# Routing by a threshold over 64 rows, and a last expert whose up matrix comes by column halves

**Profile.** The page is one execution under the profiler, slowest core; times in us unless marked ns, Lnnn a source line. Parts: engine busy times, 40 slices in busy tenths (PEclk is TensorE's granted clock), DMA queues, the critical chain, the costliest instruction groups (busy, mean ns, idle before and its releaser), DMA issues.

```text
span 1996.2 us, 20611 instructions
## 1 busy us (share of the span) xinstructions
PE 1888.0 (95%) x8724; PEld 1146.8 (57%) x8724; DVE 732.0 (37%) x1193; ACT 517.6 (26%) x819; POOL 68.8 (3%) x60
## 2 busy tenths in 40 slices
PE   8999999999999999999996999999889898988998
PEld 6788888888887888866773333333333332332332
DVE  6544444333456764776354111111111110111112
ACT  5444322222345343277622000000000000000002
POOL 2000000000014001100010000000000000000000
PEclk9999999999999999999998999999999999999999
DMA  5221323222323242211375999999999999999996
GB/s 187 85 85 64 117 96 102 98 96 95 106 89 106 74 135 99 64 64 43 131 316 242 424 429 433 432 433 434 431 432 431 434 433 431 433 430 435 430 429 288
DMA packets 48602, 504.84 MB, mean 253 GB/s; under 512 B 6336, under 2 KB 7232, under 8 KB 30336
## 3 DMA queue, kind: packets, MB, share of 16 engines
q1 hardware_dynamic: 47792, 502.49, 61.7%
q10 hardware_dynamic: 720, 1.06, 0.1%
HBM read 499.32 MB, written 4.19 MB: 252 GB/s over the span
## 4 chain that ended last, share of the span: by engine, by line
PE 65%; DMA 22%; issue 7%; DVE 3%; ACT 2%; POOL 1%; SPq 0%; ACTq 0%; DVEq 0%; POOLq 0%
PE ps L2014 34%; DMA ring_a<-in_experts_in 21%; PE ps L2352 12%; PE ps L2363 6%; PE ps L1956 4%; PE ps L2313 2%; PE ps L2335 2%; PE ps L2374 1%; POOL xacc L747 1%; PE ps L2387 1%; POOL gbl L781 0%; DVE d_lo L1228 0%; DMA x_in<-in_xT_in 0%; PE ps L2134 0%; PE ps L2117 0%
## 5 line engine op out<-in xcount | busy, mean ns | idle before, releaser
L2352 PE MATMUL ps<-ring_a,xe 128*64 128x512 f32 x1504 | 340.9, 606 | 46.6 <-DMA ring_a<-in_experts_in 45.7
L2352 PEld LDWEIGHTS ps<-ring_a,xe 128*64 128x64 f32 x1504 | 108.7, 139 | 274.6 <-issue 226.1
L1228 DVE TENSOR_TENSOR d_lo<-d_raw,d_hi 128x1024 fp32r<-128x1024 f32 x166 | 208.2, 1264 | 124.0 <-ACT d_hi L810 123.3
L2014 PE MATMUL ps<-n_hi,d_hi 128*128 128x512 f32 x448 | 176.1, 393 | 1.5 <-DVE d_lo L1228 0.8
L2014 PE MATMUL ps<-n_hi,d_lo 128*128 128x512 f32 x448 | 174.5, 389 | 0.0
L2014 PE MATMUL ps<-n_lo,d_hi 128*128 128x512 f32 x448 | 174.3, 389 | 0.0
L1448 DVE TENSOR_TENSOR hid<-hid,ps 128x512 f32<-128x512 f32 x32 | 20.6, 684 | 418.8 <-PE ps L2352 418.8
L810 ACT ACTIVATE d_hi<-d_raw 128x1024 fp32r<-128x1024 f32 x166 | 170.8, 1049 | 8.0 <-DMA d_raw<-in_tiles_in 6.2
L2363 PE MATMUL ps<-ring_a,hidT 128*64 128x512 f32 x672 | 149.8, 595 | 6.9 <-ACT hidT L1188 3.5
L1873 DVE TENSOR_TENSOR acc<-acc,ps 128x1024 f32<-128x1024 f32 x56 | 64.6, 1216 | 247.2 <-PE ps L2335 247.2
L2352 PE MATMUL ps<-ring_b,xe 128*64 128x512 f32 x544 | 121.6, 594 | 4.0 <-DMA ring_b<-in_experts_in 4.0
(11 more groups left out here) (468 smaller groups left out, 2701.6 us busy)
## 6 DMA issues: line engine op xcount, KB each, us to landing
ring_a<-in_experts_in SPq DMA_DIRECT2D x56, 4096.0 KB, 42.3
ring_b<-in_experts_in SPq DMA_DIRECT2D x28, 3072.0 KB, 43.7
d_raw<-in_tiles_in SPq DMA_DIRECT2D x166, 512.0 KB, 3.3
ring_a<-in_experts_in SPq DMA_DIRECT2D x15, 2048.0 KB, 16.6
ring_a<-in_experts_in SPq DMA_DIRECT2D x26, 1024.0 KB, 11.3
ring_b<-in_experts_in SPq DMA_DIRECT2D x6, 2048.0 KB, 32.2
ring_b<-in_experts_in SPq DMA_DIRECT2D x6, 1024.0 KB, 11.2
x_in<-in_xT_in SPq DMA_DIRECT2D x4, 512.0 KB, 6.8
```

The source lines that it names most:

```text
L1228: dve.tensor_tensor(d_lo[:, n % SLOTS, :, :], d_raw[:, n % SLOTS, :, :], d_hi[:, n % SLOTS, :, :].bitcast(F32), ALU.subtract).then_inc(t_l ...
L2014: mm = pe.matmul(bank, lt[:, n, gr.k0 + k, :], rt[:, k, :], start=k == 0 and m == 0, stop=k == gr.nk - 1 and m == 2)
L2352: mm = pe.matmul(ps[half * CAP:(half + 1) * CAP, 2 * m + q, :], xe[:, k, :], slot(e, n)[:, (2 * q + half) * S:(2 * q + half + 1) * S], sta ...
```

**Starting point.**

| of the kernel before | |
|---|---|
| median of 3 runs | 1997.85 us (1997.81 to 1999.38) |
| profiled execution, its time / its span | 1998.34 us / 1996.2 us |
| TensorE, VectorE, ScalarE busy | 1888.0, 732.0, 517.6 us |
| last `out2` matmul ends, first token picks begin | 1061.2, 1085.0 us into the span |
| first matmul of expert 0 | 1094.3 us |
| last wait of TensorE for a weight slot ends | 1919.1 us |
| table load of ScalarE | 1.28 us |
| VectorE, sum or product of 128x512 with a PSUM operand | 0.69 us |

**Task.**

```python
def expert_choice_ffn(h, w_router, w_gate, w_up, w_down):
    B, S, _ = h.shape
    cap = EC_CAPACITY * S // N_EXPERTS
    aff = jax.nn.softmax(jnp.einsum('bsd,de->bse', h, w_router).astype(jnp.float32), axis=-1)
    g, idx = lax.top_k(aff.transpose(0, 2, 1), cap)
    bidx = jnp.arange(B)[:, None, None]
    xe = h[bidx, idx]
    hid = (jax.nn.silu(jnp.einsum('becd,edf->becf', xe, w_gate))
           * jnp.einsum('becd,edf->becf', xe, w_up))
    ye = jnp.einsum('becf,efd->becd', hid, w_down) * g[..., None].astype(h.dtype)
    return jnp.zeros_like(h).at[bidx, idx].add(ye)

h2 = rms_norm_2(x, norm_ffn_g[l])
x = x + expert_choice_ffn(h2, w_router[l], w_gate_e[l], w_up_e[l], w_down_e[l])
return rms_norm_2(x, norm_f_g)
```

**Change tried.** In the routing, the shares go to PSUM as 64 rows of 256 tokens (two rows for an expert, in two groups of 32 partitions); the two sorted lists of 64 are merged into the 64th largest share of the expert, and the chosen tokens and their places come from comparisons with it and from matmuls with a triangle of ones. The partial logits of the first seven feature rows are closed inside the last `out2` group, and the eighth is added by token. Six ring loads are asked for during `out2` instead of after it. In the last expert the up matrix comes by column halves, its last two slots are moved one by one, two of the four identity matmuls go ahead to the gate slots, and the other two become sums on VectorE. The list of names of the semaphore steps, which the diff also renames, is left out.

```diff
@@ -60,7 +60,7 @@
     while g < end:
         s = place_of(g)
         room = RING - LATE - s if RING_A <= s < RING - LATE else (RING_A - s) % RING
-        if g < RING + 8 or g >= end - 4:
+        if g < RING + 8 or g >= end - 4 or end - 10 <= g < end - 8:
             n = 1
         elif g < 2 * RING + 8 or g >= end - PER:
             n = min(2, room)
...
@@ -235,8 +235,8 @@
 NORMED = {("dq", 1): [0], ("dq", 2): [1, 2], ("dq", 3): [3, 4], ("dk", 0): [5, 6], ("dk", 1): [7]}
 
 
-ROUTE_SQUARES = {("out2", 1): [0], ("out2", 2): [1], ("out2", 3): [2], ("out2", 4): [3], ("out2", 6): [4, 5],
-                 ("out2", 7): [6, 7]}
+ROUTE_SQUARES = {("out2", 1): [0], ("out2", 2): [1], ("out2", 3): [2], ("out2", 4): [3], ("out2", 6): [4, 5, 6],
+                 ("out2", 7): [7]}
 
...
-        top8 = at("top8", [NE, 8], 193.875)
-        aw = at("aw", [NE, S], 202.5)
-        awm = at("awm", [NE, S], 194.5)
-        awc = at("awc", [NE, S], 196.5)
+        affp = at("affp", [P, 2, 2, 32], 199)
+        aw = at("aw", [64, S // 2], 199.5)
+        top = at("top", [64, CAP + 1], 200.5)
+        topb = at("topb", [32, CAP + 1], 201)
+        least = at("least", [NE, CAP + 1], 201.5)
+        thr = at("thr", [NE, 1], 201.875)
+        chosen = at("chosen", [P, 2, TT, NE], 194.5, F32R)
+        counted = at("counted", [P, 2, TT, NE], 195)
+        tri_r = at("tri_r", [P, P], 195.5, F32R)
+        ones_r = at("ones_r", [P, P], 196, F32R)
+        gsum = at("gsum", [P, NE], 196.5)
...
@@ -717,8 +727,10 @@
                 load1(n)
             sp.wait_ge(mb_dve.sem, mb_dve.count(f"lo{KD - 1}"))
             load_weights(5, RING_A)
-            stage_done(sp, "out2", 7)
-            load_weights(RING_A, RING - LATE)
+            for i, row in enumerate((2, 0, 1)):
+                stage_done(sp, "out2", 2 * i + 3)
+                load_weights(RING_A + row, RING_A + row + 1)
+                load_weights(RING_A + row + 3, RING_A + row + 4)
             sp.wait_ge(t_pe.sem, t_pe.count("x3"))
             load_weights(RING - LATE, len(MOVES))
...
@@ -790,6 +802,9 @@
                 t_pool.done(pool.tensor_tensor(selm[:, :], selm[:, :], ident[:, 32 * n:32 * n + 32], ALU.add), f"sel{n}")
             t_pool.done(pool.iota(iot[:, :], pattern=[[1, CAP]], base=1, channel_multiplier=0,
                                   allow_small_or_imprecise_dtypes=True), "iota")
+            pool.wait_ge(t_pe.sem, t_pe.count("logits"))
+            t_pool.done(pool.memset(affp[:, :, :, NE:32], 0.0), "pad")
+            t_pool.done(pool.memset(top[:, 0:1], BIG), "inf")
...
@@ -1167,12 +1182,17 @@
                 chain(gr.name, gr.i)
 
             act.wait_ge(t_dve.sem, t_dve.count("raw"))
+            act.dma_start(tri_raw[:, :], tri_in[:, :]).then_inc(s_tri, 16)
             t_act.done(act.activation(esm[:, 4:8], lraw[:, :, NE], ACT.Sqrt, bias=eps[:, :], scale=1 / D), "root")
             act.wait_ge(t_dve.sem, t_dve.count("lg"))
             t_act.done(act.activation(lg[:, :, :], lg[:, :, :], ACT.Exp), "exp")
             for t, b in enumerate((0, 4, 6, 0)):
                 act.wait_ge(t_pe.sem, t_pe.count(f"x{t}"))
                 t_act.done(act.activation(x2[:, t, :].rearrange("p (d c) -> p d c", d=2), ps[:, b:b + 2, :], ACT.Copy), f"x{t}")
+
+            act.wait_ge(s_tri, 16)
+            t_act.done(act.activation(tri_r[:, :], tri_raw[:, :], ACT.Copy), "tri")
+            t_act.done(act.activation(ones_r[:, :], ones[:, :], ACT.Copy), "ones")
 
             def gathered(e):
...
@@ -1211,8 +1231,13 @@
                                    f"l{t}")
             act.wait_ge(z_dve.sem, z_dve.count("bias"))
             for t, b in enumerate((6, 7, 0, 1)):
-                act.wait_ge(last_pe.sem, last_pe.count(f"r{t}"))
-                z_act.done(act.activation(zsq[:, TT + t, :], ps[:, b, :], ACT.Square, accum_out=esm[:, 24 + t:25 + t]), f"r{t}")
+                if t < 2:
+                    act.wait_ge(last_pe.sem, last_pe.count(f"r{t}"))
+                    half = ps[:, b, :]
+                else:
+                    act.wait_ge(z_dve.sem, z_dve.count(f"all{t}"))
+                    half = acc[:, t, S:D]
+                z_act.done(act.activation(zsq[:, TT + t, :], half, ACT.Square, accum_out=esm[:, 24 + t:25 + t]), f"r{t}")
...
@@ -1356,6 +1381,9 @@
                         dve.wait_ge(s_x3, 16)
                     link(n3_dve, dve.scalar_tensor_tensor(out=xT[:, i, :], in0=xT[:, i, :], scalar=vcol("final", i),
                                                           in1=rf[:, :], op0=ALU.mult, op1=ALU.mult), f"x{i}")
+                    if i == KD - 1:
+                        dve.wait_ge(t_pe.sem, t_pe.count("partB"))
+                        t_dve.done(dve.tensor_copy(lpart[:, :], ps[:, 2, :]), "part")
                     group_done(dve, gr)
                     if i == 1:
...
@@ -1823,8 +1851,6 @@
             def per_token(c):
                 return esm[:, c:c + 4].unsqueeze(2).to_broadcast([P, TT, NE])
 
-            dve.wait_ge(t_pe.sem, t_pe.count("part"))
-            link(t_dve, dve.tensor_copy(lpart[:, :], ps[:, 2, :]), "part")
             dve.wait_ge(t_pe.sem, t_pe.count("logits"))
             link(t_dve, dve.tensor_copy(lraw[:, :, :], ps[:, 3, 0:TT * 32].rearrange("p (t c) -> p t c", c=32)), "raw")
             raw = lraw[:, :, 0:NE]
@@ -1836,19 +1862,30 @@
             dve.wait_ge(t_act.sem, t_act.count("exp"))
             link(t_dve, dve.tensor_reduce(esm[:, 24:28], lg[:, :, :], AX, ALU.add), "sum")
             link(t_dve, dve.reciprocal(esm[:, 28:32], esm[:, 24:28]), "rec")
-            link(t_dve, mul(aff[:, :, :], lg[:, :, :], per_token(28)), "aff")
+            dve.wait_ge(t_pool.sem, t_pool.count("inf"))
+            t_dve.done(mul(affp[:, :, :, 0:NE].rearrange("p n h e -> p h n e"), lg[:, :, :].rearrange("p (h n) e -> p h n e", n=2),
+                           esm[:, 28:32].rearrange("p (h n) -> p h n", n=2).unsqueeze(3).to_broadcast([P, 2, 2, NE])), "aff")
+            t_dve.done(mul(aff[:, :, :], lg[:, :, :], per_token(28)), "affk")
             dve.wait_ge(t_pe.sem, t_pe.count("affT"))
             for n in range(CAP // 8):
-                values = aw[:, :] if n else ps[0:NE, 2, :]
-                link(t_dve, dve.max(top8[:, :], values), f"top{n}")
-                link(t_dve, dve.match_replace(aw[:, :], top8[:, :], values, -1.0), f"rep{n}")
-            dve.wait_ge(t_pe.sem, t_pe.count("x3"))
-            link(t_dve, dve.tensor_scalar(awm[:, :], aw[:, :], 0.0, None, ALU.is_lt), "mask")
-            link(t_dve, dve.tensor_tensor_scan(awc[:, :], ones[0:NE, 0:1].to_broadcast([NE, S]), awm[:, :], 0.0, ALU.mult,
-                                               ALU.add), "scan")
-            link(t_dve, mul(awc[:, :], awc[:, :], awm[:, :]), "sel")
-            dve.wait_ge(t_pe.sem, t_pe.count("posT"))
-            link(t_dve, dve.tensor_copy(pos[:, :, :], ps[:, 3, 0:TT * NE].rearrange("p (t e) -> p t e", e=NE)), "pos")
+                values = aw[:, :] if n else ps[0:64, 2, 0:S // 2]
+                eight = top[:, 1 + 8 * n:9 + 8 * n]
+                link(t_dve, dve.max(eight, values), f"top{n}")
+                if n + 1 < CAP // 8:
+                    link(t_dve, dve.match_replace(aw[:, :], eight, values, -1.0), f"rep{n}")
+            link(t_dve, dve.tensor_copy(topb[:, :], top[32:64, :]), "topb")
+            link(t_dve, dve.tensor_tensor(least[:, :], top[0:NE, :], topb[0:NE, ::-1], ALU.min), "least")
+            link(t_dve, dve.tensor_reduce(thr[:, :], least[:, :], AX, ALU.max), "thr")
+            dve.wait_ge(t_pe.sem, t_pe.count("thrT"))
+            limit = ps[:, 3, 0:NE].unsqueeze(1).to_broadcast([P, TT, NE])
+            t_dve.done(dve.tensor_tensor(chosen[:, 0, :, :], aff[:, :, :], limit, ALU.is_gt), "gt")
+            t_dve.done(dve.tensor_tensor(chosen[:, 1, :, :], aff[:, :, :], limit, ALU.is_equal), "eq")
+            dve.wait_ge(t_dve.sem, t_dve.count("gt"))
+            t_dve.done(dve.tensor_reduce(gsum[:, :], chosen[:, 0, :, :].bitcast(F32).rearrange("p t e -> p e t"), AX, ALU.add), "gsum")
+            dve.wait_ge(t_pe.sem, t_pe.count("count"))
+            link(t_dve, mul(counted[:, :, :, :], chosen[:, :, :, :].bitcast(F32), ps[:, 2, 0:2 * TT * NE].rearrange(
+                "p (a t e) -> p a t e", a=2, e=NE)), "counted")
+            link(t_dve, dve.tensor_tensor(pos[:, :, :], counted[:, 0, :, :], counted[:, 1, :, :], ALU.add), "pos")
             dve.wait_ge(t_pool.sem, t_pool.count("iota"))
             gain = vec[:, col["ffn"]:col["ffn"] + KD].rearrange("p (h c) -> p c h", h=2).unsqueeze(3).to_broadcast([P, 4, 2, CAP])
 
@@ -1885,17 +1922,19 @@
                     dve.wait_ge(x_pe.sem, x_pe.count("gather", e))
                     dve.wait_ge(e_dve.sem, e_dve.count("pg1", e))
                     choose(e + 1)
-                used(dve, e, 15)
                 if e + 1 < NE:
+                    used(dve, e, 15)
                     dve.wait_ge(e_act.sem, e_act.count("s1", e))
```

(140 more changed lines are left out.)

**Outcome.** Run time stayed within half a per cent, down by 0.16%.

The changed kernel takes 1995.22 us (median of 20 runs, 1993.10 to 1998.09); the kernel before, timed beside it, 1997.91 us (median of 20). The ratio is 0.9984, with a 95% interval from 0.9978 to 0.9990: 0.16% faster, which is 3.2 us, where 6.5 us were forecast; the two medians alone differ by 2.7 us. The profiled execution took 1996.01 us, with a span of 1994.1 us (before: 1998.34 and 1996.2).

A forecast was written before the change was run, and what follows sets the result against it. The prediction took the weight stream to set the pace after the routing, then TensorE from 1919.1 us; routing 4.5 us plus tail 2.0 us (3.9 less 1.9) made 6.5 us, so 1991.3 us, range 1988.7 to 1995.3.

The forecast's parts named there:

- the routing: Stretch ahead of expert 0: sorting, merge, logits chain and table load together were to give 4.5 us.
- the last expert with the norm: End of the kernel: 3.9 us gained in the last expert less 1.9 us in the final norm, so 2.0 us.
- the weight stream passes the routing's gain on: Ahead of the first expert: the stream stands still on a full ring, so each microsecond saved should reach the last expert whole.
- the sorting: First MAX8 to the picks, 15.35 us: sorting in some 7.2 us plus about 3.5 us of other steps, 4.6 us gained.
- the table load: ScalarE, between the wait for the logits and the root: a 1.28 us load may fall behind the wait, costing 0.6 us on average.
- the logits chain: Routing, ahead of the sorting: a shorter logits chain and fewer transposes were to give 0.5 us more.
- the last expert: TensorE from 1919.1 us: two identity matmul pairs leave, the 2.85 us hole shrinks to about 1.1 us; 3.9 us gained.
- the norm: Final norm: two VectorE additions of 0.69 us between its outputs delay the last tokens' squares, costing 1.9 us.

**Why the prediction was right in direction and half wrong in size.**

The forecast was 1991.3 us (6.5 us less), in a range from 1988.7 to 1995.3; the time is 1995.22 us, at its upper edge, 3.2 us less than before (ratio 0.9984, 0.9978 to 0.9990). That is 0.16% faster, and so within the 0.2% to which the forecast gave a chance of only 0.16; to more than that it gave 0.79. Of the two terms of the sum, the routing was to give 4.5 us and gave 3.57, and the last expert with the norm was to give 2.0 us and gave nothing.

**The main cause.** The gain comes from the routing. With the routing's part of the change alone the kernel took 1994.93 us, a ratio of 0.9984, and with the end's part alone the ratio was 1.0000. In the traces the stretch from the first partial logits to the first matmul of expert 0 fell from 46.18 to 42.61 us; from there to the end it took 901.87 us before and 901.89 after. (Other executions with either end took 901.5 to 902.6 us there.)

**What was right: the weight stream passes the routing's gain on.** The forecast said that the stream stands still ahead of the first expert and that each microsecond saved there reaches the end. Kernels with 39.7, 42.2 to 42.8 and 46.5 us in that stretch had ratios of 0.9965, 0.9984 to 0.9986 and 1.0002. The middle group is the routing alone, the changed kernel, and the changed kernel with the triangle's DMA moved.

**What was right: the sorting.** First MAX8 to first picks was to shrink by 4.6 us and shrank by 4.35 (15.35 to 11.00), with MAX8 at 0.43 and the replacement at 0.41 us for 256 elements in a row against 0.69 and 0.67 for 512. That there were 64 rows instead of 16 added nothing that the times show.

**Mis-sized: the table load.** The new DMA issue on ScalarE (for the triangle of ones that the counting matmuls use) was put between the wait for the logits and the root, and of this the forecast said that "a table load of 1.28 us may now fall behind that wait: 0.6 us on average". It did fall behind it, in each execution with the DMA issue at that place: the wait for the logits is now taken by the DMA issue, and the load comes after it, at 1068.25 us, 0.7 us after the copy of the logits started, where before it lay ahead of the copy. Logits to first MAX8 took 5.14 us instead of 3.75; with the issue moved behind the exponential it took 3.49, so the place of the issue cost 1.65 us, not 0.6. The Trainium skill, ScalarE: Activation LUTs, "Step-by-step: what each stage is for", says of `exp` that the compiler has placed the load right before the ACTIVATE if its table is not active; the trace agrees, as the load follows the DMA issue and is followed by the root 0.01 us later. The section "What ACT_TABLE_LOAD costs" of the same page of the Trainium skill gives about 1283 ns for the load, and the trace's 1.28 us agrees; the drain of about 1380 ns that it adds to each switch does not show here, with 0.01 and 0.02 us of idle time around the load.

**Mis-sized: the logits chain.** A shorter chain from `out2` to the logits and fewer transposes were to gain 0.5 us. Up to the copy of the logits it lost instead: with six matmuls put inside the last `out2` group the stretch was 0.17 us longer, as `out2` ended 2.1 us later and the chain behind it was 1.9 us shorter.

**Not foreseen: the clock in the gather.** TensorE is idle while VectorE sorts; the granted clock falls to 0.50 (1.2 GHz) and comes back to 1.00 (2.4 GHz) only in the gather of expert 0. Between the first picks and expert 0 the change gained 0.78 us by this (9.29 to 8.51, the gather 5.96 to 5.19). That was luck: the forecast had not counted on it, and without it the routing would have given 2.8 us. It gives and takes: with the triangle's DMA moved, the gather took 6.46 us and most of the 1.65 us was gone. With the DMA moved and 8 matmuls added that nothing reads and that keep TensorE busy, the gather took 3.65 us and the kernel 1992.27 us (0.9965, 0.9952 to 0.9979). The Trainium skill, TensorE: Matmul & The Clock Gate, "What's actually happening", says that "the default state is throttled, and activity releases the throttle"; the traces of this stretch agree, with 0.50 while TensorE stood idle and 1.00 from 1072 us on in the kernel with the added matmuls.

**The step that failed: the last expert.** The forecast took TensorE itself for the limit there, "behind slots that have landed". Two identity matmuls and most of a hole between the up and the down slots were to leave its path: "That is 3.9 us, and the weights should land just in time for it." TensorE did lose its hole between the up and the down slots, but stood 2.13 and 0.48 us waiting for the first and third down slot, which come in pairs of 2 MB. Its last down slot ended 0.8 us earlier (counted from expert 0), not 3.9. The forecast held TensorE for the limit because it was so before, and did not ask how far behind the landed slots it ran. TensorE got the third down slot 874.9 us after expert 0's first matmul; the kernel before had come to it at about 875.75, and with the slots in pairs those 0.8 us were all there was to win. With the first four down slots moved one by one in the changed kernel, expert 0 to the end took 1.04 us less in the trace, and the ratio was 0.9976 (0.9967 to 0.9985), an interval that overlaps with that of the changed kernel.

**Mis-sized: the norm.** The two sums on VectorE were to cost 1.9 us and cost 0.82 (11.47 to 12.29 us behind the last down slot). The work up to the last output on ScalarE did take 1.4 us more, but the store that follows took 0.6 us less. With the two sums given back to TensorE this part took 11.44 us. So 0.80 gained on TensorE and 0.82 lost in the norm make the zero of the end.

**Overlooked: what a wait does to the clock.** In three of five executions with this end, the wait of 2.1 to 2.3 us for the first down slot was followed by a granted clock of 0.50, and the work from the first to the last down slot took 20.4 to 20.5 us; in the changed kernel's own trace, where the clock stayed at 1.00, it took 19.55 with all its waits. So a wait for weights here could cost 0.9 us beyond its own length, which is most of the 0.7 us by which one of these executions was longer.

**Open.** From expert 0 to the end, the five executions of kernels with the same end took from 901.54 to 902.59 us, and the clock's short falls in the expert stretch come at other places each time. Whether the two sums are worth moving could not be settled: with them back on TensorE the kernel took 1994.15 us (0.9978, 0.9968 to 0.9987). The earlier ring loads were not tried by themselves: the trace only shows that the queue stands idle before and after the change when expert 0 starts.

**What to carry to other kernels.**

When an engine's idle time is to be removed in a stretch behind a stream, measure first how far it runs behind what has landed, slot by slot and with the size of each transfer: no more than about that can be won. On ScalarE, look at what stands between a wait and an activation that needs another table; here a DMA issue put there took the wait and left the load behind it, at 1.65 us. After time is saved ahead of a matmul stage, look at its granted clock before counting the gain: here a TensorE that had idled through the sorting began the gather at half speed (5.2 to 6.5 us instead of 3.65), and a few matmuls that nothing reads, sized to end before the real work came, took 2.6 us off the stretch ahead of expert 0.

**What the runs showed of the hardware.**

- MAX8 over 64 partitions and 256 elements took 0.43 us, over 16 partitions and 512 elements 0.69 us; MATCH_REPLACE8 0.41 and 0.67. With half the elements in a row the time fell, although the rows were four times as many.
- An f32 matmul of 128x512 took 0.88 us at full clock, in two records. 18 of them, planned at half of that, turned the gain into nothing (ratio 1.0002).
- The granted clock also fell while TensorE's records show it busy: in the changed kernel from about 1067.5 to 1070.9 us, at the end of and behind a run of matmuls of 32 columns. The 24 transposes there took 4.48 us. With the triangle's DMA moved, the same matmuls stood there, the clock stayed at 1.00 in that execution, and the transposes took 2.82 us. What decides between the two is not shown.
- A wait of 2.1 to 2.3 us for a weight slot was followed by a granted clock of 0.50 in three executions and by 1.00 in one; the first down slot's eight matmul records took 2.70 to 3.62 us instead of 1.94.
